# Norming x tile by tile and splitting the first blocks of u in a hybrid decoder block

**Trace summary.** How to read it: one execution, slowest core, us unless ns; L and a number is a source line. 1 busy time by engine, 2 the same in 40 slices (tenths; PEclk the granted TensorE clock), 3 DMA queues, 4 the chain that set the end, 5 groups by cost and what they waited for, 6 DMA issues and landing times. The chain is left out here.

```text
span 401.7 us, 5343 instructions; the slowest of 8 cores (399.4 to 401.7 us)
## 1 busy us (share of the span) xinstructions
PE 366.2 (91%) x1938; PEld 311.8 (78%) x1938; DVE 297.8 (74%) x427; ACT 250.5 (62%) x370; POOL 52.3 (13%) x63
## 2 busy tenths in 40 slices
PE   3886999999999999799989999899859999999992
PEld 1884888899999998587777798788647888887881
DVE  1378776989985998994845334359978999998984
ACT  4565556266652446888977734255829888887762
POOL 0214449700020000100022500100000000000000
PEclk9996999999999999999959999999989999999999
DMA  7999899965789869996000009379967999999941
GB/s 202 321 340 320 240 325 326 300 230 167 251 269 325 273 234 253 343 323 183 1 2 0 0 2 279 140 218 321 321 216 219 316 334 345 337 293 348 345 158 52
DMA packets 26574, 95.12 MB, mean 237 GB/s; under 512 B 2802, under 2 KB 2930, under 8 KB 26548
## 3 DMA queue, kind: packets, MB, share of 16 engines
q1 hardware_dynamic: 26258, 94.72, 72.9%
q10 hardware_dynamic: 290, 0.06, 0.1%
HBM read 94.25 MB, written 0.52 MB: 236 GB/s over the span
## 5 line engine op out<-in xcount | busy, mean ns | idle before, releaser
L176 DVE TENSOR_TENSOR wlo<-raw,whi 128x1024 fp32r<-128x1024 f32 (+2 forms) x57 | 68.0, 1210 | 11.9 <-ACT whi L169 11.2
L169 ACT ACTIVATE whi<-raw 128x1024 fp32r<-128x1024 f32 (+2 forms) x57 | 58.0, 1036 | 25.9 <-PE ps L193 24.4
L176 DVE TENSOR_TENSOR wlo<-xraw,whi 128x1024 fp32r<-128x1024 f32 x54 | 64.9, 1222 | 7.5 <-ACT whi L169 6.8
L169 ACT ACTIVATE whi<-xraw 128x1024 fp32r<-128x1024 f32 x54 | 56.3, 1059 | 13.4 <-PE ps L193 13.3
L191 PE MATMUL ps<-whi,uhi 128*128 128x296 f32 (+3 forms) x176 | 59.3, 337 | 2.3 <-DVE wlo L176 2.3
L192 PE MATMUL ps<-wlo,uhi 128*128 128x296 f32 (+3 forms) x176 | 58.9, 335 | 0.0
L193 PE MATMUL ps<-whi,ulo 128*128 128x296 f32 (+3 forms) x176 | 58.8, 334 | 0.0
L191 PE MATMUL ps<-uhi,whi 128*128 128x512 f32 (+1 forms) x96 | 34.9, 364 | 4.9 <-DVE ulo L510 4.9
L256 DVE SCALAR_TENSOR_TENSOR ada_raw<-ada_raw,csil 128x1024 f32<-128x1024 f32 x32 | 38.7, 1247 | 0.0
L191 PE MATMUL ps<-whi,u2hi 128*128 128x512 f32 x88 | 36.3, 412 | 2.3 <-DVE u2lo L1299 2.3
L191 PEld LDWEIGHTS ps<-whi,uhi 128*128 128x128 f32 x176 | 33.1, 188 | 6.1 <-DVE wlo L176 4.0
(11 more groups left out here) (264 smaller groups left out, 714.2 us busy)
## 6 DMA issues: line engine op xcount, KB each, us to landing
xraw<-in_panels SPq DMA_DIRECT2D x54, 512.0 KB, 9.9
raw<-in_panels SPq DMA_DIRECT2D x50, 512.0 KB, 8.4
ada_raw<-in_w_ada SPq DMA_DIRECT2D x16, 1024.0 KB, 7.9
gsig<-in_w_ada SPq DMA_DIRECT2D x8, 1024.0 KB, 7.6
arena<-in_x SPq DMA_DIRECT2D x4, 1024.0 KB, 12.2
ada_raw<-in_panels SPq DMA_DIRECT2D x8, 512.0 KB, 9.0
raw<-in_panels SPq DMA_DIRECT2D x4, 384.0 KB, 7.4
raw<-in_panels SPq DMA_DIRECT2D x3, 444.0 KB, 9.7
```

The costliest lines, as they stand in the source:

```text
L169: act.activation(m.whi[:, n % SLOTS, 0:width(n)], raw(m, n), ACT.Copy).then_inc(m.w_hi, 1)
L176: dve.tensor_tensor(m.wlo[:, n % SLOTS, 0:width(n)], raw(m, n), m.whi[:, n % SLOTS, 0:width(n)], ALU.subtract).then_inc(m.w_lo, 1)
```

**Starting point.**

| what | us |
|---|---|
| median of 3 runs (lowest, highest) | 403.77 (403.33, 403.81) |
| the profiled execution's own time | 403.5 |
| its span, slowest core (fastest core) | 401.7 (399.4) |
| busy of that span: TensorE, VectorE, ScalarE, GpSimd | 366.2, 297.8, 250.5, 52.3 |
| TensorE busy in 38 to 46, 46 to 60, 60 to 80, 80 to 100, 100 to 140 us | 8.00, 14.00, 20.00, 20.00, 40.00 |
| TensorE busy in 140 to 190 us | 46.76 |
| ScalarE's sigmoid of c starts, lasts | 6.40, 1.02 |
| ScalarE's longest wait for GpSimd's modulation columns | 5.07 |

**Computes.**

```python
def rmsnorm(x, g):
    xf = x.astype(jnp.float32)
    y = xf * lax.rsqrt(jnp.mean(xf * xf, axis=-1, keepdims=True) + NORM_EPS)
    return (y * g.astype(jnp.float32)).astype(x.dtype)
...
    ada = jax.nn.silu(c) @ w_ada[l] + b_ada[l]
    sh1, sc1, gt1, sh2, sc2, gt2 = [a[:, None, :] for a in jnp.split(ada, 6, axis=-1)]
    u = rmsnorm(h, g_mix[l]) * (1.0 + sc1) + sh1
    z = u @ w_in[l]
    (qm, km, vm, om, ipre, fpre, q_lat, kv_lat, kr_raw,
     gate_m, gate_a) = split_cols(z, IN_SIZES)
    ...
    y = jax.nn.sigmoid(gate_m) * y_m + jax.nn.sigmoid(gate_a) * y_a
    h = h + gt1 * (y @ w_out[l])
    u2 = rmsnorm(h, g_ffn[l]) * (1.0 + sc2) + sh2
    gu = u2 @ w_ffn_in[l]
    ...
```

**Patch.** x is loaded in eight loads, not four, and squared, scaled and turned tile by tile. The first pair of modulation rows comes in two loads with a semaphore each. GpSimd no longer makes the modulation columns `aff`; ScalarE does, just ahead of each block of u. The copies of the turned tiles 4 and 5 move from ScalarE to VectorE, and so does the high part of the first key panel. Blocks 0 and 1 of u are made, subtracted and used in two halves of 512 tokens; the order of the key products in these blocks is by half, and VectorE does the modulation pairs 1 and 2 after u's block 0.

```diff
--- before.py
+++ after.py
@@ -209,7 +209,7 @@
         ada_raw = alloc("ada_raw", [P, ADA_SLOTS - 1, 2, D])
         m.graw = ada_raw[:, :, :, :].rearrange("p a s k -> p (a s) k")
         csil = alloc("csil", [P, D])
-        aff = alloc("aff", [P, 2 * KT])
+        aff, scale_bias = alloc("aff", [P, 2 * KT]), alloc("scale_bias", [P, KT])
         pos_i = alloc("pos_i", [P, NC], I32)
         pos = alloc("pos", [P, NC])
         ang, turns = alloc("ang", [P, 2, NC * ROPE // 2]), alloc("turns", [P, 2, NC * ROPE // 2])
@@ -218,16 +218,16 @@
         xs = kn(m.arena[:, 0:NC * D], NC)
 
         cols_landed, ident_landed, const_landed, rows_landed = sem("cols_landed"), sem("ident_landed"), sem("const_landed"), sem("rows_landed")
-        c_spread = sem("c_spread")
+        c_spread, ada_first = sem("c_spread"), sem("ada_first")
         diag = m.sq[:, :, :].rearrange("p a n -> p (a n)").rearrange("p (a n) -> p a n", n=P)
         pos_landed = sem("pos_landed")
-        x_landed = [sem(f"x_landed{i}") for i in range(4)]
+        x_landed = [sem(f"x_landed{t}") for t in range(NC)]
         c_landed, ada_landed, ada_done = sem("c_landed"), [sem(f"ada_landed{i}") for i in range(ADA_SLOTS)], sem("ada_done")
         c_sig, c_sil, sq_done, rms_ready, x_normed = sem("c_sig"), sem("c_sil"), sem("sq_done"), sem("rms_ready"), sem("x_normed")
         ready = sem("pool_ready")
         xt_act, xt_dve = sem("xt_act"), sem("xt_dve")
         x_turned, u_ready, ulo_ready = sem("x_turned"), sem("u_ready"), sem("ulo_ready")
-        aff_ready = sem("aff_ready")
+        aff_ready, bias_ready = sem("aff_ready"), sem("bias_ready")
         km_done, km_drained, conv_tap, conv_acc = (sem(n) for n in ("km_done", "km_drained", "conv_tap", "conv_acc"))
         km_copied = sem("km_copied")
         lat_done, lat_drained, v0_drained, v_done, v_drained = (sem(n) for n in ("lat_done", "lat_drained", "v0_drained", "v_done", "v_drained"))
@@ -246,22 +246,35 @@
 
             if n >= ADA_SLOTS:
                 eng.wait_ge(ada_done, n - ADA_SLOTS + 1)
-            eng.dma_start(ada_slot(n), io.w_ada[2 * n:2 * n + 2].rearrange("s p k -> p s k")).then_inc(ada_landed[n % ADA_SLOTS], 16)
+            if n == 0:
+                for i in range(2):
+                    eng.dma_start(ada_slot(n)[:, i, :], io.w_ada[i]).then_inc((ada_first, ada_landed[0])[i], 16)
+            else:
+                eng.dma_start(ada_slot(n), io.w_ada[2 * n:2 * n + 2].rearrange("s p k -> p s k")).then_inc(ada_landed[n % ADA_SLOTS], 16)
 
         def ada_pair(dve, n):
 
-            dve.wait_ge(ada_landed[n % ADA_SLOTS], 16 * (n // ADA_SLOTS + 1))
             for i in range(2):
+                if n == 0 and i == 0:
+                    dve.wait_ge(ada_first, 16)
+                else:
+                    dve.wait_ge(ada_landed[n % ADA_SLOTS], 16 * (n // ADA_SLOTS + 1))
                 w = ada_slot(n)[:, i, :]
                 ins = dve.scalar_tensor_tensor(out=w, in0=w, scalar=1.0, in1=csil[:, :], op0=ALU.mult, op1=ALU.mult,
                                                accum_out=m.ada[:, 2 * n + i:2 * n + i + 1])
             ins.then_inc(ada_done, 1)
 
+        def parts(k):
+
+            return (slice(0, 4), slice(4, NC)) if k < 2 else (slice(0, NC),)
+
+        lows = lambda k: sum(len(parts(i)) for i in range(k + 1))
+
         @block.sync
         def _(sp):
-            for i in range(4):
-                sp.dma_start(xs[:, 2 * i:2 * i + 2, :], io.x[2 * i * P:(2 * i + 2) * P, :].rearrange("(t p) n -> p t n", p=P)).then_inc(x_landed[i], 16)
-                if i == 0:
+            for t in range(NC):
+                sp.dma_start(xs[:, t, :], io.x[t * P:(t + 1) * P, :]).then_inc(x_landed[t], 16)
+                if t == 0:
                     sp.dma_start(m.const[:, 0:P], io.const[:, 0:P]).then_inc(ident_landed, 16)
             for n in range(FIRST):
                 ada_load(sp, n)
@@ -295,17 +308,15 @@
             pool.wait_ge(cols_landed, 16)
             c = COLS["b_sc1"][0]
             own.then(pool.tensor_scalar(m.cols[:, c:c + 2 * KT], m.cols[:, c:c + 2 * KT], 1.0, 1.0, ALU.add, ALU.mult))
-            for i in range(NC // 2):
-                s = m.stat[:, 2 * i:2 * i + 2]
-                pool.wait_ge(sq_done, 2 * i + 2)
+            own.wait()
+            g = COLS["g_mix"][0]
+            pool.tensor_tensor(scale_bias[:, :], m.cols[:, c:c + KT], m.cols[:, g:g + KT], ALU.mult).then_inc(bias_ready, 1)
+            for t in range(NC):
+                s = m.stat[:, t:t + 1]
+                pool.wait_ge(sq_done, t + 1)
                 own.then(pool.tensor_scalar(s, s, 1.0 / D, EPS, ALU.mult, ALU.add))
                 own.wait()
-                pool.tensor_tensor(m.stat[:, NC + 2 * i:NC + 2 * i + 2], s, m.neghalf[:, 0:2], ALU.pow).then_inc(rms_ready, 1)
-
-            for k in range(KT):
-                pool.wait_ge(ada_done, k + 1)
-                pool.tensor_scalar(aff[:, KT + k:KT + k + 1], m.ada[:, 2 * k:2 * k + 1], col(m, "b_sh1", k), 1.0, ALU.add, ALU.mult).then_inc(aff_ready, 1)
-                pool.tensor_scalar(aff[:, k:k + 1], m.ada[:, 2 * k + 1:2 * k + 2], col(m, "b_sc1", k), col(m, "g_mix", k), ALU.add, ALU.mult).then_inc(aff_ready, 1)
+                pool.tensor_tensor(m.stat[:, NC + t:NC + t + 1], s, m.neghalf[:, 0:1], ALU.pow).then_inc(rms_ready, 1)
 
             pool.wait_ge(const_landed, 16)
             step = lambda ins: (own.then(ins), own.wait())
@@ -338,7 +349,7 @@
                 own.wait()
                 pool.tensor_tensor(m.stat[:, 4 * NC + 1:4 * NC + 2], s, m.neghalf[:, 0:1], ALU.pow).then_inc(ql_rms, 1)
 
-            pool.wait_ge(u_ready, KT)
+            pool.wait_ge(u_ready, lows(KT - 1))
             pool.memset(m.vaug[:, :, :, MD:VA], 1.0).then_inc(ready, 1)
             latent_scale()
             query_scale()
@@ -353,28 +364,33 @@
             act.wait_ge(c_spread, 1)
             act.activation(csil[:, :], banks(m, 6, D), ACT.Sigmoid).then_inc(c_sig, 1)
             for t in range(NC):
-                act.wait_ge(x_landed[t // 2], 16)
+                act.wait_ge(x_landed[t], 16)
                 if t >= 2:
                     act.wait_ge(sq_done, t - 1)
                 act.activation(temp[:, t % 2, :], xs[:, t, :], ACT.Square, accum_out=m.stat[:, t:t + 1]).then_inc(sq_done, 1)
             act.wait_ge(sq_done, NC)
             act.wait_ge(pos_landed, 16)
             act.activation(pos[:, :], pos_i[:, :], ACT.Copy).then_inc(pos_ready, 1)
-            for t in range(4, NC):
+            for t in range(6, NC):
                 act.wait_ge(x_turned, t + 1)
                 act.activation(xs[:, t, :], banks(m, 2 * (t % 3), D), ACT.Copy).then_inc(xt_act, 1)
-                if t == 5:
-                    split_hi(act, m, P_KM)
-            act.wait_ge(xt_act, 4)
-            act.wait_ge(xt_dve, 4)
+            act.wait_ge(xt_act, 2)
+            act.wait_ge(xt_dve, 6)
+            act.wait_ge(bias_ready, 1)
             for k in range(KT):
+                act.wait_ge(ada_done, k + 1)
+                shift, scale = aff[:, KT + k:KT + k + 1], aff[:, k:k + 1]
+                act.activation(shift, m.ada[:, 2 * k:2 * k + 1], ACT.Identity, bias=col(m, "b_sh1", k)).then_inc(aff_ready, 1)
+                act.activation(scale, m.ada[:, 2 * k + 1:2 * k + 2], ACT.Identity, scale=col(m, "g_mix", k), bias=scale_bias[:, k:k + 1]).then_inc(aff_ready, 1)
+                if k >= 2:
+                    act.wait_ge(ulo_ready, lows(k - 2))
                 act.wait_ge(aff_ready, 2 * k + 2)
-                if k >= 2:
-                    act.wait_ge(ulo_ready, k - 1)
-                args = dict(scale=aff[:, k:k + 1], bias=aff[:, KT + k:KT + k + 1])
-                act.activation(kn(uhi[:, k, :], NC), xs[:, :, k * P:(k + 1) * P], ACT.Identity, **args)
-                act.activation(kn(temp[:, k % 2, :], NC), xs[:, :, k * P:(k + 1) * P], ACT.Identity, **args).then_inc(u_ready, 1)
+                for part in parts(k):
+                    to, src = kn(uhi[:, k, :], NC)[:, part, :], xs[:, part, k * P:(k + 1) * P]
+                    act.activation(to, src, ACT.Identity, scale=scale, bias=shift)
+                    act.activation(kn(temp[:, k % 2, :], NC)[:, part, :], src, ACT.Identity, scale=scale, bias=shift).then_inc(u_ready, 1)
                 if k in (0, 2, 4):
+                    act.wait_ge(m.w_lo, P_KM + 1)
                     split_hi(act, m, P_KM + 1 + k // 2)
 
             def keys_in(t):
@@ -383,7 +399,7 @@
                     act.wait_ge(conv_acc, t - 1)
                 else:
                     act.wait_ge(ready, 4)
-                    act.wait_ge(ulo_ready, KT)
+                    act.wait_ge(ulo_ready, lows(KT - 1))
                 act.activation(temp[:, t % 2, :], banks(m, 2 * t, S), ACT.Copy).then_inc(km_copied, 1)
 
             def conv_first(t):
@@ -484,7 +500,7 @@
 
             def scaled(t):
 
-                dve.wait_ge(rms_ready, t // 2 + 1)
+                dve.wait_ge(rms_ready, t + 1)
```

(48 more changed lines are left out.)

**Outcome.** About level: a run takes 0.38% less time than it did.

| | before | changed |
|---|---|---|
| median of 15 runs (lowest, highest), us | 403.77 (402.57, 405.23) | 402.35 (401.28, 421.50; without that one execution 403.36) |
| profiled execution: time; span of slowest core, of fastest core | 403.5; 401.7, 399.4 | 402.83; 401.0, 396.8 |

The ratio is 0.9962, with a 95% interval of 0.9948 to 0.9977: faster by 1.5 us, where 2.9 were forecast.

What follows compares the result with a forecast made beforehand. The bound was x's path: load, square, turn, copy, u, key products, then TensorE nearly without a gap. 1.9 + 1.8 - 0.5 = 3.2 us earlier keys, about 0.4 lost later: 400.9 us, range 399.7 to 402.6.

Steps and rivals of the forecast that it cites:

- an earlier start of the turns: Start of x's path: the first turn needs one squared tile, not two, so turning starts near 10.0 us, 1.9 earlier.
- the turns are one unbroken block on TensorE: Turning of x's tiles before the keys: TensorE starts at 11.91 us and is busy for 17.18 us.
- The term of the halves: Between turns and keys: halving the ACTIVATE pair (1.23 us each) and the subtraction leaves about 1.8 us off the path.
- the two column operations: On ScalarE ahead of u: about 0.25 us each, an estimate, putting 0.5 us back on the path.
- The low clock at the start of the keys: First key products: the clock of 0.51 stays, since TensorE still idles over 3 us before them.
- GpSimd's columns going away has no effect on TensorE: Before the keys: the 5.07 us wait for GpSimd's columns goes, which TensorE had not felt.
- VectorE is ready just in time: Before the keys: VectorE has two more copies and the panel's copy, but ends them near 30 us.
- The loss of 0.4 us in the DMA-full stretch: Later, where DMA is full and TensorE is busy for 6.44 of 8 us: about 0.4 us is lost.
- The rival of the prediction: Second key block waits as panels and modulation loads wait for VectorE's later pairs; 405 us; chance of slower 0.07.
- its second half: The DMA-full stretch holds its time, so all is given back and VectorE's extra 2.5 us add on.

**Why the prediction was right in direction and twice too large.**

The forecast was 400.9 us, a gain of 2.9: the keys start 3.2 us earlier (1.9 from an earlier start of the turns, 1.8 from the halves, less 0.5 for the columns), and 0.4 us is lost later. The kernel went from 403.77 to 402.35 us, ratio 0.9962 (0.9948 to 0.9977). That is inside the stated range, 0.25 us from its upper end. (The terms as written add up to 2.0 for the start and 2.8 for the whole; that changes nothing.)

**The main cause of the gain is the tile-wise start of x.** With only that part undone, and all the rest of the change kept, the kernel took 403.91 us, a ratio to the kernel before of 1.0007 (0.9994 to 1.002), and its cores 1.49 us more than those of the changed kernel (1.16 to 1.81). The step of the prediction that says that the turns are one unbroken block on TensorE, so that an earlier first tile moves all of them, held: they start 1.05 us earlier and end 1.64 us earlier. Its size was too large for the start (1.05, not 1.9), because it took the end of the sigmoid of c as fixed. c lands later when x comes in eight loads: the sigmoid starts at 6.86 us instead of 6.11, and with x in pairs again at 6.03, and the first square stands behind it.

The further 0.6 us at the end of the turns was in no term of the prediction. The matmuls of the first tile start 0.22 us apart, those from the third tile on 0.11, and the second tile took a median of 1.9 us in this profile and 2.7 in the kernel before. But the length of the turns differs from profile to profile (medians over the cores of 16.3 to 17.3 us in the seven profiles with x tile by tile, of 16.8 to 17.2 us in the three with pairs), so this part is not shown to come of the change.

**The term of the halves was mis-sized.** The wait of TensorE between turns and keys fell from 4.87 to 4.09 us, by 0.78 and not by 1.3. An ACTIVATE of 512 columns takes 0.80 us (0.71 from start to start, where one of 1024 columns takes 1.14) and not half of 1.23, a subtraction 0.69. So the halves took 1.4 us off and not 1.8, and the two column operations, for which the prediction had an estimate of 0.5 without a row behind it, put 0.61 us back. The low clock at the start of the keys stayed, as forecast.

**The step that failed is that GpSimd's columns going away has no effect on TensorE.** That VectorE is ready just in time was right up to the first key product, where its earlier work ends at 29.5 us and it then idles 1.22 us; it was looked at no further. The columns had held GpSimd back; without them its rotary angle work starts near 32.5 us instead of 61.6, beside VectorE's busiest stretch. Beside it, VectorE's operations with two SBUF inputs take 1.41 to 1.75 us instead of 1.22, VectorE's low part of u (`ulo`) for the third key block comes late, and TensorE waits a median of 0.9 us for it. Reckoned from the end of the turns, the third key block starts after 17.96 us in the kernel before and 17.98 in the changed one: all that the halves and the columns had won is gone there. This was tested by delaying only GpSimd's angle work: VectorE's operations went back to 1.22 us, the second wait vanished, and the cores took 1.03 us less (0.61 to 1.45). With u's blocks whole instead, the cores took 0.30 us more (-0.03 to 0.60), though the keys then start 1.4 us later after the turns. With the angle work delayed in both, whole blocks cost 2.1 us (433.09 against 431.02 us, on another chip that granted a clock near 0.84), of which about 1.4 us is left between cores at like clocks. That fits halves that are worth something once the angle work is out of the way, and is not shown beyond that.

**The loss of 0.4 us in the DMA-full stretch did not happen.** The lead is 1.5 us at the latents and 1.8 us at the last matmul.

**The rival of the prediction** (slower, since panels and modulation loads come late, the second key block waits and the DMA-full stretch holds its time) was right that a key block would wait, but it was the next block, for 0.9 us, and the cause was VectorE slowed by GpSimd and not a late load; its second half did not come.

So of 3.2 us at the key start, 2.4 came, about 1 went again before the third key block, and 1.5 us was left. The time came out inside the range partly by luck: the start, the halves and GpSimd's angle work fell short of the forecast by about 0.9, 0.5 and 1 us, against 0.6 us from shorter turns and 0.4 us from the loss that did not come. What stays open is why c lands later, and how much the halves are worth with the angle work delayed, since the number of matmuls at the low clock ahead of the third block also changes, and differs from core to core.

**What to carry to other kernels.**

When work is taken off an engine, look at what stood behind it in that engine's queue: it now runs earlier, and beside other things. Follow a change of the critical path for two or three blocks past the first product, with the supplier's busy time per block against the consumer's: a supplier without gaps (VectorE here) turns a slowdown into a wait, and an earlier start into nothing. One semaphore wait that moves GpSimd's unhurried work to where VectorE has idle time was worth 1.0 us, beside the 1.3 us that the whole change gained on the same chip. A part that seems worth little when it is undone (the halves, 0.3 us) may be worth more once what hides it is gone, so it is worth measuring again after a repair.

**What the runs showed of the hardware.**

- A VectorE operation of 128x1024 with two SBUF inputs takes 1.22 us alone and 1.30 to 1.75 us beside GpSimd's operations; a one-column GpSimd operation takes 0.26 us alone and 2.22 us beside VectorE.
- A 4 KB load on ScalarE's queue landed about 0.7 us later when x came over SyncE's queue in eight loads of 512 KB and not in four of 1 MB. By the start of the sigmoid that needs it, as medians over the cores: 6.66 to 6.88 us in six profiles with eight loads and 6.30 in a seventh, 6.03 to 6.16 in three with four.
- With 4.1 to 5.5 us of idleness ahead of the keys TensorE began them, or fell soon after, at a granted clock of 0.50 in every kernel; 5 to 13 matmuls ran at that clock (0.43 us from one to the next instead of 0.23), and the number differed between cores of one execution: with 5.47 us of idleness in each, five cores of one profile had 5 to 7 and three had 11 to 13.
